# Attention scores from one query table, contracting over the 64 rows of a head half, the two maps issued alternately

### What is the reference?

```python
def diff_core(q1, q2, k1, k2, v, lam):          # differential attention: two maps for each head
    scale = q1.shape[-1] ** -0.5                 # q1, q2, k1, k2: 64 wide; v: 128 wide
    a1 = softmax(einsum('bqhd,bkhd->bhqk', q1, k1) * scale, axis=-1)
    a2 = softmax(einsum('bqhd,bkhd->bhqk', q2, k2) * scale, axis=-1)
    return einsum('bhqk,bkhe->bqhe', a1 - lam * a2, v)

def neighbourhood_attention(q, k, v, kc, vc, rpb):   # one map for each head, 64 wide
    s_win = q . k of the window * scale + bias(rpb), masked by columns
    s_ctx = q . kc * scale
    p = softmax(concat([s_win, s_ctx]))
    return p_win . v + p_ctx . vc
```

### What was edited?

`QT` loses its second plane and holds every query row once. The two memsets and their semaphore go. ScalarE evacuates the queries of a tile with one activation on 128 partitions, where there were two on 64. A score matmul takes the 64 rows of its head half from `QT` and `KT`. In the differential stage the matmuls of a wide unit are issued map 0 and map 1 for the first 512 columns, then map 0 and map 1 for the last 256; the order was map 0 whole, then map 1 whole.

```diff
-        QT, KT = st.sb("QT", [P, CQ, 2, TOK]), st.sb("KT", [P, CQ, TOK])
+        QT, KT = st.sb("QT", [P, CQ, TOK]), st.sb("KT", [P, CQ, TOK])
...
-        loads, zeroed = st.sem("loads"), st.sem("zeroed")
+        loads = st.sem("loads")
...
-                pe.wait_ge(zeroed, 2)
 
                 def score(u):
                     t, h = units[u]
-                    for j in range(maps):
-                        g = maps * u + j
-                        if g >= 2:
-                            pe.wait_ge(exps, g - 1)
-                        c, half = (h, j) if diff else (h // 2, h % 2)
-                        q = QT[:, c, half, t * P:(t + 1) * P]
-                        for a, b in ((0, 512), (512, TOK)) if wide[u] else ((0, CTX),):
-                            mm = nc.tensor.matmul(S[:, g % 2, a:b], q, KT[:, c, a:b], start=True, stop=True)
-                        mm.then_inc(scores, 1)
+                    spans = ((0, 512), (512, TOK)) if wide[u] else ((0, CTX),)
+                    for n, (a, b) in enumerate(spans):
+                        for j in range(maps):
+                            g = maps * u + j
+                            if n == 0 and g >= 2:
+                                pe.wait_ge(exps, g - 1)
+                            c, half = (h, j) if diff else (h // 2, h % 2)
+                            rows = slice(64 * half, 64 * half + 64)
+                            mm = nc.tensor.matmul(S[:, g % 2, a:b], QT[rows, c, t * P:(t + 1) * P], KT[rows, c, a:b],
+                                                  start=True, stop=True)
+                            if n == len(spans) - 1:
+                                mm.then_inc(scores, 1)
...
-                    for half in range(2):
-                        rows = slice(64 * half, 64 * half + 64)
-                        ins = nc.scalar.activation(QT[rows, :, half, t * P:(t + 1) * P],
-                                                   S[rows, t % 2, 0:CQ * P].rearrange("p (c n) -> p c n", n=P),
-                                                   ACT.Copy, scale=64 ** -0.5)
-                    ins.then_inc(evq, 1)
+                    nc.scalar.activation(QT[:, :, t * P:(t + 1) * P], S[:, t % 2, 0:CQ * P].rearrange("p (c n) -> p c n", n=P),
+                                         ACT.Copy, scale=64 ** -0.5).then_inc(evq, 1)
...
-                nc.vector.memset(QT[64:128, :, 0], 0.0).then_inc(zeroed, 1)
-                nc.vector.memset(QT[0:64, :, 1], 0.0).then_inc(zeroed, 1)
```

### What did one profiled run look like?

How to read it: one execution, slowest core, us unless ns; L and a number is a source line. 1 busy time by engine, 2 the same in 40 slices (tenths; PEclk the granted TensorE clock), 3 DMA queues, 4 the chain that set the end, 5 groups by cost and what they waited for, 6 DMA issues and landing times. The chain is left out here.

```text
span 5812.0 us, 34230 instructions
## 1 busy us (share of the span) xinstructions
PE 2705.2 (47%) x10865; PEld 1112.4 (19%) x10865; DVE 2896.0 (50%) x6063; ACT 417.1 (7%) x964; POOL 3161.5 (54%) x2742
## 2 busy tenths in 40 slices
PE   7977788303333333233333469668600333333343
PEld 2533554100000000000000025345400000000000
DVE  1139643885556656556443011664587555554410
ACT  0012440000000000000000000233000000000000
POOL 1004201577777777777777520230177777777764
PEclk9988898656666666566566679889855566655556
DMA  7100111689999999999999841010188999999997
GB/s 265 51 22 0 18 39 48 241 296 362 373 354 381 364 368 377 347 376 366 371 381 358 303 159 58 8 18 39 41 298 309 357 347 359 366 349 370 369 324 272
DMA packets 459048, 1468.11 MB, mean 253 GB/s; under 512 B 58990, under 2 KB 97090, under 8 KB 458866
## 3 DMA queue, kind: packets, MB, share of 16 engines
q0 software_dynamic: 368640, 1342.34, 62.4%
q1 hardware_dynamic: 81596, 116.43, 6.1%
q10 hardware_dynamic: 8634, 7.14, 0.4%
HBM read 1459.62 MB, written 6.13 MB: 252 GB/s over the span
## 5 line engine op out<-in xcount | busy, mean ns | idle before, releaser
L1580 DVE CUSTOM_DVE_ANT_0 peer_U<-peer_U,peer_H 128x1024 f32<-128x1024 f32 x1280 | 1547.4, 1225 | 1405.4 <-DMA peer_U<-in_peer_u_dram,peer_expert 1330.3
L1550 PE MATMUL tile_acc<-peer_V,peer_spread 128*32 128x512 f32 x5120 | 1094.0, 1001 | 2122.4 <-DMA peer_V<-in_peer_v_dram,peer_turned 2088.6
L1471 POOL DMA_INDIRECT peer_V<-in_peer_v_dram,peer_turned x1280 | 1409.1, 1101 | 633.5 <-issue 369.6
L1464 POOL DMA_INDIRECT peer_U<-in_peer_u_dram,peer_expert x1280 | 1437.5, 1123 | 423.3 <-issue 386.1
L1550 PEld LDWEIGHTS tile_acc<-peer_V,peer_spread 128*32 128x32 f32 x5120 | 212.4, 153 | 2928.2 <-issue 2928.2
L338 PE MATMUL proj_acc<-proj_w,HT 128*128 128x512 f32 (+2 forms) x1280 | 482.1, 538 | 3.0 <-DVE PR L366 3.0
L660 POOL MEMSET glascore_Q<- 128x8192 f32 x2 | 13.8, 6924 | 539.5 <-POOLq L100 539.5
L338 PEld LDWEIGHTS proj_acc<-proj_w,HT 128*128 128x128 f32 x1280 | 243.1, 191 | 235.3 <-issue 217.7
L1200 POOL TENSOR_TENSOR X<-X,out_part 128x512 f32<-128x512 f32 x20 | 25.3, 1265 | 462.9 <-DVE out_part L1190 462.9
L366 DVE COPY PR<-proj_acc 128x512 f32<-128x512 f32 (+2 forms) x80 | 49.3, 622 | 378.7 <-PE proj_acc L338 378.7
L1565 DVE TENSOR_TENSOR peer_partout<-tile_acc,peer_G 128x1024 f32<-128x1024 f32 x10 | 12.2, 1222 | 447.0 <-PE tile_acc L1550 447.0
(11 more groups left out here) (253 smaller groups left out, 3286.2 us busy)
## 6 DMA issues: line engine op xcount, KB each, us to landing
setup_ada<-in_ada_w_dram SPq DMA_DIRECT2D x12, 2048.0 KB, 15.9
peer_ada<-in_ada_w_dram SPq DMA_DIRECT2D x24, 1024.0 KB
proj_w<-in_w_in_dram SPq DMA_DIRECT2D x10, 2048.0 KB, 7.9
peer_U<-in_peer_u_dram,peer_expert POOLq DMA_INDIRECT x1280
peer_V<-in_peer_v_dram,peer_turned POOLq DMA_INDIRECT x1280
out_w<-in_w_out_dram SPq DMA_DIRECT2D x2, 4096.0 KB, 14.8
query_w<-in_peer_wq_dram SPq DMA_DIRECT2D x4, 2048.0 KB, 15.9
Y<-mods SPq DMA_DIRECT2D x8, 512.0 KB, 7.3
```

The costliest lines, as they stand in the source:

```text
L1464: pool.indirect_dma_start(s.U[:, n % RING], None, u_rows, bass.IndirectOffsetOnAxis(ap=s.expert[:, j % 2, k:k + 1], axis=0)).then_inc(ug[n ...
L1471: pool.indirect_dma_start(s.V[:, n % RING], None, v_rows, bass.IndirectOffsetOnAxis(ap=s.turned[:, (j - 1) % 2, e:e + 1], axis=0)).then_in ...
L1550: mm = nc.tensor.matmul(acc[32 * i:32 * i + 32, (j - 1) % 2, half], s.spread[:, e * 32:e * 32 + 32], s.V[:, n % RING, 512 * half:512 * hal ...
L1580: nc.vector.tensor_tensor_reduce(out=s.U[:, n % RING], in0=s.U[:, n % RING], in1=s.H[:, tiles[j]], scale=1.0, scalar=0.0, op0=ALU.mult, op ...
```

### How long did it take before?

| what | before |
|---|---|
| time, median of 3 runs | 5837.58 us (5821.87 to 5840.70) |
| profiled execution, its own time | 5813.81 us |
| profiled execution, span | 5812.0 us |
| busy: PE, PEld, DVE | 2705.2, 1112.4, 2896.0 us |
| busy: ACT, POOL | 417.1, 3161.5 us |
| mean DMA rate | 253 GB/s |

### What was expected?

At the differential heads, six tiles of eight transposes (about 1.7 us each) become the limit; in their steady part TensorE is not last. Head savings 4.5 + 5 + 2 = 11.5 us off 5837.6 give 5826 us, 5802 to 5848 in 8 of 10.

### Faster or slower?

Slower: a run takes 1.1% more time than it did.

| what | before | after |
|---|---|---|
| time, median of 10 runs | 5832.77 us (5820.98 to 5851.72) | 5895.85 us (5888.34 to 5905.02) |
| ratio to before | | 1.0106, 95% interval 1.0092 to 1.0121 |
| profiled execution, span | 5812.0 us | 5890.8 us |
| busy: PE, DVE, ACT | 2705.2, 2896.0, 417.1 us | 2806.2, 2878.9, 407.7 us |
| granted TensorE clock, mean of the span | 0.695 | 0.675 |

What follows compares the result with a forecast made beforehand.

Steps and rivals of the forecast that it cites:

- the sum: Over the attention stages' heads: 4.5 + 5 + 2 = 11.5 us off 5837.6, so 5826 us, 0.2%.
- the steady part of the neighbourhood stages: Steady neighbourhood units: neighbouring score matmuls share a half of the array and cannot overlap; no term in the sum.
- strongest way to a slower end: Differential stages: half-filled or overlapped scores lower the clock, 32 wide units take 1.5 us more each, about 5875 us; slower 0.12.
- The heads of the differential stages: Without memsets key copies start about 5 us earlier: 4.5 us back in the first layer, 5 us in the second.
- The heads of the neighbourhood stages: Memsets half as long: about 2 us back in the first layer, nothing in the second, where VectorE waits 14.86 us.
- The 2 us term: Head of the first layer's neighbourhood stage: about 2 us back from dropping memsets half as long as the differential ones.
- The steady differential part: Wide differential units: VectorE waits 1.97 us for ScalarE, TensorE is not last; side-by-side maps change nothing.

### Why was the prediction wrong?

The forecast was 5826 us, a gain of 0.2%; measured were 5895.85 us, a loss of 1.06% (interval 0.92 to 1.21%).

**The main cause, which the sum left out: TensorE's clock in the neighbourhood stages.** With score matmuls over 64 of the 128 rows, TensorE was granted half the clock, 1.2 GHz, in nearly all of these stages (a mean of 0.51 and 0.53 of the full 2.4 GHz, where the kernel before had 0.86 and 0.82), although it was busy for 90 of 90 us in a window of the second one. The stages went from 98.7 to 138.7 us and from 95.5 to 132.8 us, 77.3 us together; the differential stages gave 9.7 us back. Contracting over 128 rows again, with all else as changed (a score is then the sum over two head halves, so this serves the timing only), gave 99.0 and 99.6 us and a time of 0.9966 of that before; putting the neighbourhood stages alone back gave 0.9983. Leaving the 64-row scores and widening the output matmuls of these stages from 64 to 128 columns also brought the clock to 1.00 in the wide units and the first stage to 99.5 us, with 0.9981 of the time before. So the cause is not a price of the 64-row matmul itself (a pass of it takes at least 376 ns, of the 128-row one 379 ns) but the clock of the whole stage: with 64-row scores and 64-column outputs together it stayed at the half level, and with either of them at 128 it rose to the full one.

The Trainium skill says in "TensorE: Matmul & The Clock Gate", Part 1, that the clock is set by how busy TensorE has been lately, and that sustained work releases it. In this case being busy was not enough: 78 us without a pause ran at 0.50, while the differential stage, busy for 55.48 of 70.00 us, had 1.00. By the page's rule alone the neighbourhood stages would have kept their time.

**The failing step.** The prediction put the steady part of the neighbourhood stages at nothing: it said only that neighbouring score matmuls cannot overlap there, and counted the head. It did not ask which engine sets the pace there. TensorE does: in the kernel before its matmuls follow one another with hardly any idle time (33.84 of 35.00 us busy in a window of wide units), so a change of the clock there is paid in full. In place of nothing came 77.3 us. The prediction did name the falling clock as its strongest way to a slower end, with 5875 us, but placed it in the differential stages, at 1.5 us for each of 32 wide units, and gave a slower end a chance of 0.12. There the wide units stayed at 1.00 and 5.5 us, with VectorE and ScalarE setting the pace, and issuing the maps one after the other changed nothing (131.0 us either way). That a lower clock can follow from half-filled score matmuls was right; the stage was wrong, and the price too, as a wide neighbourhood unit at the half clock took 3.4 us more. That 5875 us lies near the measured time is chance. The stage to fear for was the one in which TensorE had no slack. That its outputs have 64 columns, and those of the differential stage 128, may be why the clock stayed low in the one and not in the other; this was not tried in the differential stages.

**The heads of the differential stages: right.** Forecast were 4.5 and 5 us back; 3.8 and 5.9 us came. The first score followed the first transpose after 8.9 us, where it had taken 14.7. Of these 5.8 us two were lost again in the first layer, where the narrow units after the head ran at a mean clock of 0.62. With 128-row scores this stage had a mean clock of 0.96 instead of 0.89 and took 129.7 us instead of 131.0, so the feared fall of the clock did come in the differential stages too, in their narrow units, and cost about 1.3 us between these two profiles.

**The heads of the neighbourhood stages: half right.** About 2 us were counted for the first layer and none for the second, because there VectorE waits for the bias table. In the second layer the wait grew from 14.86 to 18.52 us, so nothing came back, as forecast. In the first layer the kernel before did not wait for the table; with the short head and 128 rows the first wide unit waited 3.65 us for it, and the stage took 99.0 us against 98.7. The 2 us term was nothing.

**The steady differential part: right.** The prediction held that TensorE is not last there and that cheaper scores change nothing. The scores of a unit fell from 2.75 to 2.24 us, and the period stayed at 5.5 us.

### What carries over to other kernels?

Before matmuls are made smaller, in rows or in columns, look for the stages in which TensorE follows on itself without idle time, and at the granted clock there: what is saved in a matmul is small against the loss if the whole stage then runs at the lower clock (here nothing was saved and 77.3 us were lost). When every matmul of a stage becomes longer by nearly the same factor, those that were not touched too, it is the clock and not the change's own matmuls. Columns that cost next to nothing (0.05 us for twelve passes) can hold the clock as well as zero rows that need a memset: with the wider outputs the kernel took 0.9981 of the time before, with the padded table in the neighbourhood stages 0.9983.

### What did the runs show of the hardware that was not expected?

- TensorE busy for 78.00 of 78.00 us and for 90.00 of 90.00 us was granted 0.50 of the clock throughout, with 64-row scores, 128-row transposes and 64-column outputs. The same stream with 128-row scores (64 of the rows zeros), or with 128-column outputs, had 1.00. All of these streams had been at 0.50 before; only the first did not leave it.
- Adding work made the stage faster: with twice the output columns, 138.7 us became 99.5.
- Twelve output passes of 128 columns took 1.50 us and of 64 columns 1.45 us, both at the full clock.
- The eight score passes of a differential unit over two row halves took 2.24 us in both issue orders; over 128 rows they took 2.75 us map by map and 2.77 us alternately. The saving thus comes with the 64 rows and not with the alternation. Four score passes of a neighbourhood unit, which all use one half, saved nothing (1.55 against 1.51 us, both at the full clock). No run here shows what the saving comes from.
